# Routing and tail redone around raw residual halves, in a two-layer hybrid decoder trunk

**Profile.** How to read it: one execution, slowest core, us unless ns; L and a number is a source line. 1 busy time by engine, 2 the same in 40 slices (tenths; PEclk the granted TensorE clock), 3 DMA queues, 4 the chain that set the end, 5 groups by cost and what they waited for, 6 DMA issues and landing times.

```text
span 1742.0 us, 21229 instructions
## 1 busy us (share of the span) xinstructions
PE 1668.4 (96%) x8636; PEld 1427.6 (82%) x8636; DVE 1350.3 (78%) x1200; ACT 1057.2 (61%) x923; POOL 42.0 (2%) x32
## 2 busy tenths in 40 slices
PE   7989999998998997899999999999999999999996
PEld 6968888877998996788888888888888888888875
DVE  5766666664874565788988988989889888889985
ACT  5545434454553233577777777777777677777774
POOL 0000000000000620000000000000000000000000
PEclk9999999997999998899999999999999999999999
DMA  9534555453530013399999999999999999999980
GB/s 301 186 123 171 174 192 195 166 183 109 169 122 25 25 49 122 119 371 370 362 357 374 336 372 373 350 368 336 370 375 367 346 377 331 365 374 369 362 293 24
DMA packets 220075, 450.84 MB, mean 259 GB/s; under 512 B 10286, under 2 KB 58316, under 8 KB 219980
## 3 DMA queue, kind: packets, MB, share of 16 engines
q1 hardware_dynamic: 219148, 447.93, 71.8%
q10 hardware_dynamic: 832, 1.57, 0.3%
HBM read 448.43 MB, written 1.05 MB: 258 GB/s over the span
## 4 chain that ended last, share of the span: by engine, by line
PE 62%; DVE 3%; ACT 1%; issue 1%; ACTq 0%; DVEq 0%
PE ps L510 18%; PE ps L512 18%; PE ps L511 18%; PE ps L863 1%; PE ps L550 1%; PE ps L875 1%; PE ps L879 1%; DVE w_lo L1484 1%; PE ps L957 1%; PE ps L959 1%; ACT w_hi L1069 1%; PE ps L970 0%; PE ps L971 0%; DVE odd L1801 0%; ACT hn L1093 0%
## 5 line engine op out<-in xcount | busy, mean ns | idle before, releaser
L1484 DVE TENSOR_TENSOR w_lo<-raw,w_hi 128x2048 fp32r<-128x2048 f32 x426 | 972.8, 2292 | 207.0 <-ACT w_hi L1069 205.3
L1069 ACT ACTIVATE w_hi<-raw 128x2048 fp32r<-128x2048 f32 x421 | 806.8, 1918 | 248.5 <-PE ps L512 245.2
L510 PE MATMUL ps<-w_hi,x_both 128*128 128x512 f32 x1104 | 440.0, 399 | 14.1 <-DVE x_both L1508 7.5
L512 PE MATMUL ps<-w_hi,x_both 128*128 128x512 f32 x1104 | 432.9, 392 | 0.0
L511 PE MATMUL ps<-w_lo,x_both 128*128 128x512 f32 x1104 | 432.5, 392 | 0.0
L510 PEld LDWEIGHTS ps<-w_hi,x_both 128*128 128x128 f32 x1104 | 209.1, 189 | 59.1 <-issue 7.3
L512 PEld LDWEIGHTS ps<-w_hi,x_both 128*128 128x128 f32 x1104 | 208.8, 189 | 45.1
L511 PEld LDWEIGHTS ps<-w_lo,x_both 128*128 128x128 f32 x1104 | 209.3, 190 | 41.7
L510 PE MATMUL ps<-w_hi,ff 128*128 128x512 f32 x576 | 224.9, 390 | 2.1 <-DVE ff L1697 1.4
L512 PE MATMUL ps<-w_hi,ff 128*128 128x512 f32 x576 | 224.4, 390 | 0.0
L511 PE MATMUL ps<-w_lo,ff 128*128 128x512 f32 x576 | 224.2, 389 | 0.0
(11 more groups left out here) (329 smaller groups left out, 1464.6 us busy)
## 6 DMA issues: line engine op xcount, KB each, us to landing
raw<-in_w_moe SPq DMA_DIRECT2D x336, 1024.0 KB, 6.8
raw<-in_w_dense SPq DMA_DIRECT2D x42, 1024.0 KB, 5.0
raw<-in_w_in_odd SPq DMA_DIRECT2D x16, 1024.0 KB, 5.7
raw<-in_w_in_even SPq DMA_DIRECT2D x12, 1024.0 KB, 10.9
raw<-in_w_ple_gate SPq DMA_DIRECT2D x8, 1024.0 KB, 5.3
raw<-in_w_out_even SPq DMA_DIRECT2D x4, 1024.0 KB, 6.2
raw<-in_w_out_odd SPq DMA_DIRECT2D x4, 1024.0 KB, 5.3
raw<-in_w_ple_proj SPq DMA_DIRECT2D x4, 512.0 KB, 3.9
```

The costliest lines, as they stand in the source:

```text
L510: pe.matmul(acc, lh, rh, start=first, stop=False)
L512: return pe.matmul(acc, ll, rh, start=False, stop=final)
L1069: act.activation(w_hi[:, n % SPLIT, :], raw[:, n % RAW, :], ACT.Copy).then_inc(hi_rdy, 1)
L1484: dve.tensor_tensor(w_lo[:, n % SPLIT, 0:width], raw[:, n % RAW, 0:width], w_hi[:, n % SPLIT, 0:width].bitcast(F32), ALU.subtract).then_in ...
```

**Old kernel.**

| | before |
|---|---|
| median of 3 runs | 1743.27 us (1740.18 to 1744.14) |
| the profiled execution | 1743.81 us, span 1742.0 us |
| TensorE busy | 1668.4 us, 96% |
| VectorE busy | 1350.3 us, 78% |
| ScalarE busy | 1057.2 us, 61% |
| granted TensorE clock, mean | 0.974 |

**Reference program.**

```python
def rmsnorm(x, g, eps=RMS_EPS):
    xf = x.astype(jnp.float32)
    y = xf * lax.rsqrt(jnp.mean(xf * xf, axis=-1, keepdims=True) + eps)
    return (y * g.astype(jnp.float32)).astype(x.dtype)
...
    logits = (xt @ w_router).astype(jnp.float32)
    top_logit, top_idx = lax.top_k(logits, TOP_K)
    gates = jax.nn.softmax(top_logit, axis=-1).astype(xn.dtype)
...
        hb = jax.nn.silu(xb @ w1[e]) * (xb @ w3[e])
        return (hb @ w2[e]) * gate[:, None]
...
            h = h + odd_mixer(hn, w_in_odd[j], conv_w_qkv[j], a_log[j], dt_bias[j], onorm_gain[j],
                              w_out_odd[j])
            hn = rmsnorm(h, ln_ffn[i])
            h = h + moe_swiglu(hn, w_router[j], w1_moe[j], w3_moe[j], w2_moe[j])
        gate = jax.nn.sigmoid(rmsnorm(h, ln_ple[i]) @ w_ple_gate[i])
        h = h + gate * (p[i] @ w_ple_proj[i])
    return rmsnorm(h, ln_final)
```

**Patch.**

- The router's weights (and the 16 decay and beta columns of the odd mixer) are held as one stationary block, high and low parts beside each other, and the split tokens move past it, 512 columns a matmul; the result is copied out and turned back by four small matmuls that also add the parts.
- The norm ahead of the experts and the one ahead of the last gate no longer scale the tokens first: TensorE turns the raw residual `h` in halves of 512 columns, and the reciprocal root is applied later, to the logits, to the slots of an expert (in the SiLU and in the gate factor) or to the gate's sum in the sigmoid.
- The sum of squares is taken in two halves. The gather takes the raw residual; the gain is applied as the gathered tokens are split.
- The projection of the per-layer input of layer 1 (24 matmuls) moves from the tail to the routing; its result is parked in `hn`, copied there by ScalarE. The two half-width weight pieces of each projection become one piece.
- The first pair scatters nothing. The third pair no longer gathers for the next one, and a pair of the counted loop gathers for itself at its start, so the gather behind the last pair is gone. A pair waits for a copy of its slot factors.
- In the tail the fourth piece of gate weights has a place of its own, the gate's product goes token tile by token tile, and the final norm and the stores go by tile and half.

```diff
+            def turn_h(n, half, tiles=(0, 1)):
+
+                for t in tiles:
+                    for k in range(4):
+                        at = (k % 2) * SEQ + t * P
+                        chunk = slice((4 * half + k) * P, (4 * half + k + 1) * P)
+                        last = pe.transpose(ps[:, N_BANKS[n][2 * half + k // 2], at:at + P], h[:, t, chunk], ident)
+                        if t == NT - 1 and k % 2:
+                            last.then_inc(n_ps, 1)
...
-            def small_product(norm, bank, width, wh, wl, done):
+            def small_product(norm, bank, x, ws, width, done):
+
+                for k in range(KC):
+                    first(norm, k)
+                    last = pe.matmul(ps[0:width, bank, :], ws[:, k, :], x[:, k * 2 * SEQ:(k + 1) * 2 * SEQ],
+                                     start=(k == 0), stop=(k == KC - 1))
+                last.then_inc(done, 1)
+
+            def small_turn(i, bank, width, at_sum, done):
+
+                cols = width // 2
                 for t in range(NT):
-                    for k in range(KC):
-                        if t == 0:
-                            first(norm, k)
-                        tok = slice(t * P, (t + 1) * P)
-                        last = product(ps[:, bank, t * width:(t + 1) * width], (xs_hi[:, k, tok], xs_lo[:, k, tok]),
-                                       (wh[:, k, :], wl[:, k, :]), k == 0, k == KC - 1)
+                    for u in range(2):
+                        last = pe.matmul(ps[:, bank, t * cols:(t + 1) * cols],
+                                         small_t[i][0:width, u * SEQ + t * P:u * SEQ + (t + 1) * P],
+                                         con[0:width, at_sum:at_sum + cols], start=(u == 0), stop=(u == 1))
                 last.then_inc(done, 1)
 
-            small_product(3, 3, 2 * HEADS_D, wba_hi, wba_lo, ba_ps)
+            small_product(3, 3, x_both, wba_s, 4 * HEADS_D, small_ps)
...
-            for j in range(2):
-                both_tokens_out((4 + 2 * j, 5 + 2 * j), P_OUT_O + 2 * j)
-
-
-            norm_x(4)
-            small_product(4, 4, NE, wrt_hi, wrt_lo, lg_ps)
+            both_tokens_out((4, 5), P_OUT_O)
+            turn_p(1, 3)
+            split_wait(P_OUT_O + 2)
+            tokens_out((6, 7), (xs_hi, xs_lo), P_OUT_O + 2, 0)
+            pe.wait_ge(h_ready, H_AT[4][0] - 1)
+            turn_h(4, 0)
+            split_wait(P_OUT_O + 3)
+            tokens_out((6, 7), (xs_hi, xs_lo), P_OUT_O + 3, 1, early=half_done)
+            pe.wait_ge(pT_lo, 2)
+            pe.wait_ge(h_ready, H_AT[4][0])
+            turn_h(4, 1, (0,))
+            pe.wait_ge(h_ready, H_AT[4][1])
+            turn_h(4, 1, (1,))
+            pe.wait_ge(small_lo, 2)
+            pe.wait_ge(n_lo, KC * 4 + 4)
+
+            def proj_o(upto):
+
+                while at[0] < upto:
+                    c, j, t = at[0] // 4, at[0] // 2 % 2, at[0] % 2
+                    last = proj(P_PROJ_O, c, j, t, 4 + 2 * j + t)
+                    if at[0] == 4:
+                        last.then_inc(gt_ps, 1)
+                    if at[0] == 7:
+                        last.then_inc(piece_used, 1)
+                    at[0] += 1
+
+            at = [0]
+            split_wait(P_PROJ_O)
+            proj_o(3)
+            small_product(4, 0, rx_both, wrt_s, 2 * NE, small_ps)
+            proj_o(4)
+            pe.wait_ge(small_sb, 2)
+            small_turn(1, 1, 2 * NE, C_S8, smallT_ps)
+            proj_o(7)
             pe.wait_ge(mk_rdy, 1)
...
+            proj_o(8)
+
+
+            def gather(banks, slot_bank):
+
+                for q, bank in enumerate(banks):
                     for c in range(2):
                         for t in range(NT):
                             chunk = slice((2 * q + c) * P, (2 * q + c + 1) * P)
...
                             last = pe.matmul(ps[:, bank, c * SEQ:(c + 1) * SEQ], hn_lo[:, t, chunk], sel[:, t, :],
                                              start=False, stop=(t == NT - 1))
                     last.then_inc(m_xg_ps, 1)
+                for u in range(2):
+                    for t in range(NT):
+                        last = pe.matmul(ps[:, slot_bank, 2 * u:2 * u + 2], sel[:, t, u * P:(u + 1) * P].bitcast(F32),
+                                         gsel[:, u, t, :], start=(t == 0), stop=(t == NT - 1))
+                last.then_inc(m_slot_ps, 1)
 
...
-            pe.wait_ge(m_hlo, NT)
+            pe.wait_ge(m_hlo, 2 * NT)
             pe.wait_ge(m_sel, 1)
-            gather()
-            def pair(b):
+            pe.wait_ge(n_lo, KC * 5)
+            pe.wait_ge(pp_sb, 1)
+            gather(G_FIRST, 4)
+            pe.wait_ge(m_slot, 1)
+            pe.wait_ge(pp_sb, 2 * NT)
...
+                if own:
+                    pe.wait_ge(m_sel, b + 1)
+                    pe.wait_ge(m_sT, b * 2 + 0)
+                    gather(G_BANK, 3)
                 up(0, 0)
-                scatter(b * 4)
+                if not opening:
+                    pe.wait_ge(m_slot, b + 1)
+                    scatter(b * 4 - 2)
                 up(1, 0)
-                pe.wait_ge(m_add, b * 8 + 4)
+                if not opening:
+                    pe.wait_ge(m_add, b * 8 + 0)
...
+                    elif following:
                         pe.wait_ge(m_sel, b + 2)
                         pe.wait_ge(m_sT, b * 2 + 2)
-                        gather()
-                    pe.wait_ge(m_glo, b * STEPS + (s + 1))
+                        gather(G_BANK, 3)
...
-                pair(b)
+                pair(b, b == 0, False, b < PLAIN - 1)
             pe.wait_ge(tab_rdy, 1)
...
-            pe.wait_ge(m_xlo, npair * 4 + 4)
-            turn_p(1)
-            scatter(npair * 4)
-            embed(1, lambda i: pe.wait_ge(lo_rdy, npair * PER_PAIR + (P_MOE + i + 1)),
-                  lambda: pe.wait_ge(m_add, npair * 8 + H_MOE[1]))
+            extras = pe.value_load(blk_i[0:1, 15:16], min_val=NE // 2 - PLAIN, max_val=(NE + MAX_OVER + 1) // 2 - PLAIN)
+            npair = Turn(extras, PLAIN)
+            with pe.Fori(0, extras) as extra:
+                b = Turn(extra, PLAIN)
+                pair(b, False, True, False)
+
+            scatter(npair * 4 - 2)
+            for half in range(2):
+                pe.wait_ge(m_add, npair * 8 + (2 * half - 2))
+                turn_h(5, half)
+            for t in range(NT):
+                for j in range(2):
+                    for half in range(2):
+                        i = 2 * j + half
+                        if t == 0:
+                            pe.wait_ge(lo_rdy, npair * PER_PAIR + (P_MOE + i + 1))
+                        wh, wl = split_of(i, 512) if i < SPLIT else (
+                            w.rearrange("p (k n) -> p k n", n=512) for w in (last_hi, last_lo))
+                        for k in range(4):
+                            if t == 0 and j == 0:
+                                pe.wait_ge(n_lo, KC * 5 + 4 * half + k + 1)
+                            xk = tuple(v[:, 4 * half + k, t * P:(t + 1) * P] for v in (xs_hi, xs_lo))
+                            last = product(ps[:, GATE_BANK[t][j], :], xk, (wh[:, k, :], wl[:, k, :]),
+                                           half == 0 and k == 0, half == 1 and k == 3)
+                    last.then_inc(gt_ps, 1)
...
-            norm_std(4, h_is(4))
...
+            def tokens_split_hi(t, half):
+
+                part = slice(half * 512, (half + 1) * 512)
+                act.wait_ge(h_ready, H_AT[4][0] - 2 + 2 * half + t)
+                act.activation(hn_hi[:, t, part], h[:, t, part], ACT.Copy).then_inc(m_hhi, 1)
+
+            splits(P_OUT_O + 3)
+            for t in range(NT):
+                tokens_split_hi(t, 0)
+            p_first(1, 3)
+            for t in range(NT):
+                half_square(4, t, 0, hn[:, t, 0:512])
+            splits(P_PROJ_O)
+            norm_hi(4, range(0, 4), rx_hi)
+            load_table(ACT.Sqrt)
+            tokens_split_hi(0, 1)
+            half_square(4, 0, 1, hn[:, 0, 512:D])
+            half_root(4, 0)
+            splits(P_MOE)
+            norm_hi(4, range(4, 8), rx_hi)
+            tokens_split_hi(1, 1)
+            half_square(4, 1, 1, hn[:, 1, 512:D])
+            half_root(4, 1)
+            small_out(1, 2 * NE, 0)
+            load_table(ACT.Exp)
+            act.wait_ge(lg_max, 1)
+            for t in range(NT):
+                last = act.activation(r_e[:, t, :], r_l[:, t, :], ACT.Exp, scale=rstd[:, 4, t:t + 1],
+                                      bias=r_nmx[:, t:t + 1])
+            last.then_inc(lg_exp, 1)
+            splits(P_MOE + 1)
...
+            def proj_out(j, t):
+                act.activation(pp[:, t, j * 512:(j + 1) * 512], ps[:, 4 + 2 * j + t, :], ACT.Copy).then_inc(pp_sb, 1)
+
+            act.wait_ge(gt_ps, 1)
+            proj_out(0, 0)
+
+            def tokens_hi(done, banks=G_BANK):
+                for q, bank in enumerate(banks):
+                    act.wait_ge(m_xg_ps, done + (q + 1))
```

(146 more changed lines are left out.)

417 lines of the change are left out of this document (197 added, 220 removed).

**Outcome.** The kernel now needs 0.61% less time.

| | before | changed |
|---|---|---|
| median | 1743.7 us (4 runs) | 1732.53 us (4 runs, 1729.52 to 1735.31) |
| ratio to before | | 0.9939, 95% interval 0.9913 to 0.9964 |
| the profiled execution | 1743.81 us, span 1742.0 | 1735.31 us, span 1733.1 |
| granted clock, mean | 0.974 | 0.977 |

The account below looks back on a forecast made before the run. TensorE was taken to set the time, with gains only where it waits or does small work. Routing 7, decay columns 5 and tail 9.7 sum to 21.7 us, so 1721.5 us, range 1711 to 1732.

Parts of the forecast that it names:

- The decay columns: Odd mixer: eight matmuls of 512 columns take about 4 us, the turn 1, replacing 48 small matmuls; saved 5 us.
- The routing: Output projection to first expert matmul: logits 10 us sooner, first scatter saves 1.8, copies and turns given back; net 7 us.
- 10 had been forecast, less 1.5 of turns: Routing: logits about 7 us behind the output projection, 10 us sooner; 1.5 us of turns inside the projection given back.
- The 3.5 us given back for copies ahead of the first pair: Routing, on ScalarE: copies of the parked projection, a weight split and the slot copy cost 3.5 us.
- The tail: After the last pair: gather gone 3.9 us, way to the gate 3.3, end 2.5; together 9.7 us saved.
- One row was misread there: Tail: took 1691.42 as the last expert matmul, 18.3 us before the gate's first at 1709.73; expected about 11.5.
- 3.5 had been given back for the late fourth piece: Tail: the fourth gate piece, split behind the squares, holds TensorE about 3.5 us, leaving 3.3 us saved.
- the expert pairs should not change: Expert pairs: no change in time, though their token splits take eight instructions for four.
- the 3.9 us booked for the gather behind the last pair: End of the last pair: the gather from 1684.8 to 1688.7 goes, 3.9 us saved, counted in the tail.
- a scatter of zeros, booked with the routing: First pair: dropping the first scatter, eight matmuls, saves 1.8 us.
- The rival in the forecast: Four pair borders: gather and chained copies starve weight splits, TensorE waits about 6 us each, 1746 us; slower given 0.04.

Follow-up runs that it names:

- the other split order: The changed kernel with one weight piece fewer split ahead of the token split in the gate norm of layer 0, on ScalarE and VectorE: 1728.59 us, ratio 0.9909.

**Why the forecast of 1721.5 us missed 1732.5 us.**

**The direction and the parts that were meant to gain were right.** Joined router and decay weights, half turns, and a tail by halves were forecast to save time, and did. The decay columns, forecast at 5 us, saved 7.0 in the profile; with that part alone undone the stage took 5.4 to 6.8 us more. The routing saved 7.6 us, and 7.0 had been forecast with 1.8 of a scatter that stands in the pairs, so it gave 2.4 more than its share: the logits come 33.0 us after the output projection starts instead of 40.8 (10 had been forecast, less 1.5 of turns). The ranking then takes 1.1 us less and the gather 3.9 us instead of 5.5, at a granted clock of 1.00 instead of 0.50, where the forecast had left both as they were. The moved projection now fills TensorE's waits there, which is the likely reason and was not tested apart. The 3.5 us given back for copies ahead of the first pair were of the right size: the wait is 3.46 us where 1.41 stood before, and the eight slot matmuls take 0.95. That the clock is at half for 6.3 us behind that wait was not forecast. The tail takes 41.1 us instead of 47.4, 6.3 less, where 5.8 had been forecast (before, four small turns, 0.4 us, lie between the last expert matmul and the start of this count). One row was misread there: 1691.42 us is a weight split of ScalarE that starts in the middle of the last down product, and the last expert matmul ended at 1694.11; from that end to the gate's first matmul are 15.6 us before and 8.6 after, 7.0 less where 6.8 had been forecast, so the misreading cost nothing, by luck. The gate's product takes 24.8 us instead of 22.0, 2.8 more where 3.5 had been given back for the late fourth piece; only 1.19 us of it is the wait for that piece, and most of the rest is half clock at its start (granted 0.50 from 1699.7 to 1703.1). From the last gate matmul to the end are 7.7 us instead of 10.2, as forecast.

**The step that failed: "the expert pairs should not change", and the 3.9 us booked for the gather behind the last pair.** By these terms the pairs would be 5.7 us shorter (a scatter of zeros, booked with the routing, and one gather, booked with the tail). They came out 9.7 us longer in the profile, 15.4 us off, more than the 11 us by which the time missed. The gather's matmuls had been priced as work that goes. They were also what TensorE did while ScalarE and VectorE split the last gated tile. Without them TensorE waits 1.80 us at the end of the third pair and 1.82 us at the end of the fourth, and 1.32 us behind the gather that now stands at the start of the fourth. At the border between these two pairs no work was saved at all, since the gather only moved; the border grew from 107.6 to 115.1 us, of which 3.1 are the two waits and 3.5 half clock (two stretches of 24 matmuls that took 7.2 us each instead of 5.5). With a gather put back at every pair's end, one more than the changed kernel has, the border fell to 108.3 us, no wait over 0.6 us was left in the pairs, and the median went from 1732.5 to 1728.4 us (a difference that the intervals of the two do not clear by themselves). The rest of the 15.4 us: 3.2 at the last pair's end, where the gather's 3.9 us brought only 0.7; 2.9 in the first pair (half clock behind the 3.46 us wait); and 1.9 spread over the pairs, which stay in every variant (245.3 us a pair for 244.5; 0.7 of this at the border, where the timeline now has eight slot matmuls of 0.95 us in one row; not tested apart).

The size of this step depends on the clock. The border takes 115.1 us where the clock fell behind both waits (the changed kernel's profile), 113.5 where it fell behind one (two other kernels with the same border), and 111.9 where it did not fall (another). So the waits and what comes with them cost about 3.6 us at the border in every execution, against the 108.3 us of the border with a gather, and each fall of the clock 1.7 us more. At the last pair's end the removed gather brought 2.3 us without a fall and 0.7 with one.

**The rival in the forecast had the place and not the mechanism.** It had let the split chains starve the weight splits at four borders, 6 us each. In the trace TensorE has no new wait for weights in the pairs; what waits is the token side, at one border, at the end of the last pair and ahead of the first. The longer token splits cost at most 0.7 us where a gather covers them (a border of 108.3 us for 107.5, slot matmuls included).

**A term that was left out: layer 0.** The forecast has no term for it. When the projection's two half pieces became one, the point up to which weights are split ahead of the tokens moved as well: one more weight piece is split there, 2.2 us on VectorE's queue, and TensorE waits 4.19 us instead of 2.04 ahead of the gate product; 3.7 us with the clock. Splitting one piece less there, with the merged piece kept, gave 2.8 us back in its stage; so the order costs it, not the merge.

**The main cause of the measured time.** The changed kernel is 11 us faster in the medians, 8.9 in the profiled executions. There the decay product, the routing and the tail take 20.9 us less (7.0, 7.6 and 6.3). The DeltaNet stage, which the change does not touch, takes 1.4 less besides, which is no gain of the change: it took 155.9 us before and 154.5 to 156.4 in the kernels that share the changed code. And 13.4 us are given back: 9.7 in the pairs, mainly because the moved and the missing gather uncovered TensorE's waits for the split of the last gated tile and of the gathered tokens, with half clock behind them, and 3.7 in layer 0. Three edits at the places where TensorE waits longer (gather back at the pairs' ends, the two waits ahead of the first pair moved behind its first products, one piece fewer split in layer 0) bring 1719.5 us, 13 us less and clear of the noise, 2 us under the forecast. That it comes out under the forecast is no merit of the sum: 3.6 us of these 13 are the wait ahead of the first pair, which the forecast had booked as a cost. So the sum failed in what was uncovered, not in what was removed.

**What stays open.** Whether the clock falls behind a wait of 1.3 to 1.8 us differs from execution to execution. With filler matmuls ahead of the waits it stayed up in the profile, but it did so in one without them too, and the gain in the medians, 1 to 3 us, is within the uncertainty. The changed kernel's profile is that of its longest run, with a fall behind all three waits, so the losses in the pairs are at their largest there. How often the clock falls on average is not settled; that the missing gather is the cause of the waits is. Putting it back at the third pair's end alone, and leaving it out behind the last, was not tried.

**What to carry to other kernels.**

Work that looks wasted may be the cover of another engine's latency: before pricing it as a gain, read what the critical engine would wait for at that place if it were gone (here turn, copy and subtract of the last tile: 1.8 us of wait and up to 1.7 us of half clock against 3.9 us of gather, and against nothing at the border where the gather only moved). Put a wait where the buffer it protects is first written, not ahead of the stage: moving two waits by two products gave 4 to 5 us in the stages. Where weight columns are few, keep them stationary and move the tokens: 48 matmuls of 16 columns took 10.2 us, eight of 512 took 3.4, both at half clock.

**What the runs showed of the hardware.**

- A wait of 3.46 us was followed by half clock in the profiles of all five kernels that have it (granted 0.50 to 0.55 in the 3 us behind it), for 6.3 us in the changed kernel and 2.8 to 3.7 in the others. Waits of 1.3 to 1.8 us were followed by it in some executions: after three of three in the changed kernel's profile, two of three in that with the waits ahead of the first pair moved back (0.72 over 3.3 us) and in that with the old decay product, none of three in that with the other split order.
- The number of moved columns did not set the time of the small matmuls. With 128 columns held, those with 8 moved columns and those with 16 both started every 0.21 us at half clock, and those with 8 every 0.11 to 0.15 us at full clock; the weight load of 128 columns is shown with 333 ns at half clock, that of 32 columns with 128 ns. The Trainium skill, "TensorE: Matmul & The Clock Gate", section "LDWEIGHTS (loading the stationary operand)", says that the load's time goes by the number of its columns and not by the contraction; the trace agrees in direction for the columns (128 against 333 ns) and no run here varies the contraction alone; the 107 ns that its rule gives for 128 columns come near the pitch at full clock and not to the durations shown.
- "Busy" does not show the low clock: stretches with 2.00 of 2.00 us busy held 6 matmuls or 10. The count beside the busy time does.
